# Attention weights turned by the vector engine, and a seven-product gate projection in another order

## The chip, the cores and the metric

One Trainium2 chip, of which the kernel uses one core. The core has a matrix engine (TensorE, PE in the profile, with its weight loads as PEld), a vector engine (VectorE, DVE), a scalar engine (ScalarE, ACT), a general engine (GpSimd, POOL) and a queue engine (SyncE, SP) that here issues nearly all DMAs. The metric is the device time of one execution in microseconds, smaller is better. Before the change it is 770.05 us (median of 3 runs, 769.61 to 771.47).

## What is computed

One layer of a hybrid decoder trunk for 256 tokens of width 1024, followed by a mixture of experts:

```
h = RMSNorm(x);  z = h @ W_in          # q/k/v, three gates of 1024 columns, pooling and RWKV columns
y_A = causal attention, 8 heads x 64   # branch A
y_B = RWKV-7 time mixing               # branch B, ends in a normalisation over each head
y_C = multi-scale causal pooling       # branch C
x  += (sum_b sigmoid(gate_b) * (y_b @ P_b)) @ W_out
x  += HierMoE(RMSNorm(x))              # top-2 of 8 experts in the best of 4 groups
out = RMSNorm(x)
```

The part that matters is the gates. For each of the three branches (C, A, B, in this order) `sigmoid(h @ W)` is needed with W of 1024 x 1024. The kernel takes W in two pieces of 512 columns, so there are six pieces: gC0, gC1, gA0, gA1, gB0, gB1. The experts' weights, 32 experts of 6 MB, are all read.

## The kernel before

Everything is float32. The program is written by hand for each engine. A plan of "fills" (names such as `gB1a`) says which PSUM bank each result of PE goes to. `full` counts closed fills, `drained` counts banks that have been read out. Each engine works strictly in its written order, and each wait in that order holds everything behind it.

The trunk comes first. After the projections, DVE, PE and ACT invert small triangular matrices for RWKV in five levels (lines 733 to 778 on PE, L1703 and L1664 on DVE). Then PE turns the attention weights of 8 heads (`pT`, L790: three 128x128 transposes a head into PSUM, copied back by ACT at L1344) and multiplies them with the values (`pv_pair`, L803 and L806). After that the order on PE is: X0, gate piece gC0, SA0, pool products, gC1, St, branch C, X1, gA0, SA1, gA1, Y0 and Y1, branch A, gB0, va, gg, gB1, branch B, the output product, and the router. Branch means the product of `y` with P (L866).

A gate piece is computed by a scheme of seven products instead of eight (`gate_half`, L841). h and the piece are each cut into 2 x 2 quarters, sums of quarters are formed (`x_sums` once, `weight_sums` and `last_weight_sum` for each piece, all on DVE), and seven products of four 128-row matmuls of 256 columns go to the banks a, b and d. ACT copies three running sums of bank a and one of bank d out in between (L1354), DVE adds them up (`combine`), and ACT takes the sigmoid (L1357). `part_full` counts products that are ready to be copied, `part_ok` the copies, `w_sum_ok` the weight sums.

Branch B needs `kt`, the normalised output of RWKV. ACT takes a square root (L1396), and DVE makes a reciprocal of 1024 columns (L1815), four more steps, and the product with gg (L1823). DVE's order there is: `combine(4)`, `last_weight_sum(5)`, the normalisation, `combine(5)`, `merge("B")`. The numbers 0 to 5 stand for gC0 to gB1. PE waits for the reads of gg0 and gg1 (L1823) ahead of branch B, and SP waits for the same reads ahead of the third quarter of the first expert weights (L393).

Trunk weights come into three slots of a ring. SP waits for the last product that used the slot, then issues the next piece (`trunk_piece`, L405). After the last pieces SP issues expert weights into every buffer that comes free, each with a wait on PE's progress, and reloads x into `x2` (L441) for the residual sum. The first expert product releases further buffers (`first_k0`, `first_done`). From then on SP refills a buffer whenever a group of expert products is done.

## Time and profile before

| | us |
|---|---|
| median of 3 runs | 770.05 |
| the profiled execution | 768.82 |
| span in its profile | 767.1 |
| PE busy | 606.2 (79%) |
| DVE busy | 220.8 (29%) |
| ACT busy | 117.1 (15%) |
| POOL busy | 36.3 (5%) |
| DMA moved | 245.80 MB |

The profile is of one execution. Its span is 1.7 us shorter than its own time, since the start and the end of the launch lie outside. A line such as L841 is a line of the kernel before. "Idle before" in a row is the time for which the engine stood still ahead of the instruction, and behind the arrow is what released it. The chain of waits leads from the end back to the start, and names at each moment the work on which the end depended.

### The profile page before, as it was taken

What the parts mean: (1) busy time and instruction counts of PE and PEld (TensorE: products, weight loads), DVE (VectorE), ACT (ScalarE), POOL (GpSimd) and SP (SyncE); (2) the same over time, 40 slices, a digit from 0 to 9 for tenths busy, and PEclk for the clock granted to TensorE, in tenths of its full rate; (3) what the DMA queues carried; (4) which work ended last, traced back from release to release, by engine and by line L of the source; (5) the groups of instructions that cost most, each with busy time, mean ns of one, the idle gap of its engine ahead of it and who ended that gap; (6) DMA issues with size and microseconds to landing.
All of it is one profiled execution on the core that took longest, in us unless ns stands there. A gap on an engine that the chain in (4) does not pass through costs nothing.

```text
span 767.1 us, 9624 instructions
## 1 busy us (share of the span) xinstructions
PE 606.2 (79%) x4103; PEld 350.8 (46%) x4103; DVE 220.8 (29%) x439; ACT 117.1 (15%) x276; POOL 36.3 (5%) x83
## 2 busy tenths in 40 slices
PE   7999999999999999998866566566466566566655
PEld 6888864988586774654232131132132122122112
DVE  1548467893434472254110010010001001001002
ACT  2324042443022221212000000000000000000002
POOL 8400002010000000000000000000000000000001
PEclk9999999999999999999988788778769769879888
DMA  9932350003443499989999999999999999999994
GB/s 372 392 110 110 111 218 3 4 1 110 172 158 109 129 395 428 422 316 442 420 431 436 431 435 427 429 434 434 432 427 432 434 434 431 427 431 436 435 420 199
DMA packets 16241, 245.80 MB, mean 320 GB/s; under 512 B 1744, under 2 KB 1744, under 8 KB 6864
## 3 DMA queue, kind: packets, MB, share of 16 engines
q1 hardware_dynamic: 16032, 245.05, 76.4%
q8 instruction: 25, 0.41, 0.2%
q10 hardware_dynamic: 144, 0.26, 0.1%
q14 instruction: 8, 0.07, 0.0%
q0 software_dynamic: 32, 0.00, 0.0%
HBM read 244.26 MB, written 1.05 MB: 320 GB/s over the span
## 4 chain that ended last, share of the span: by engine, by line
PE 58%; DMA 37%; DVE 2%; issue 1%; SPq 1%; ACT 0%; DVEq 0%
DMA ring<-in_exp_w_dram 34%; PE ps L619 11%; PE ps L841 9%; PE ps L1093 9%; PE ps L866 5%; PE ps L1148 4%; PE ps L984 4%; DMA ring<-in_last_quad_w_dram 3%; PE ps L733 1%; PE ps L758 1%; PE ps L628 1%; PE ps L747 1%; PE ps L717 1%; PE ps L1122 1%; PE ps L1066 1%
## 5 line engine op out<-in xcount | busy, mean ns | idle before, releaser
L1093 PE MATMUL ps<-ring,xg 128*32 128x512 f32 x468 | 125.7, 720 | 43.7 <-DMA arena<-in_exp_w_dram 43.7
L1093 PE MATMUL ps<-late,xg 128*32 128x512 f32 x224 | 63.2, 728 | 48.6 <-DMA ring<-in_exp_w_dram 48.6
L1995 DVE TENSOR_TENSOR hid<-silu,ps 128x512 f32<-128x512 f32 x8 | 5.5, 686 | 245.6 <-PE ps L1093 209.9
L1148 PE MATMUL ps<-ring,hidT 128*32 128x512 f32 x204 | 58.5, 709 | 16.6 <-DMA arena<-in_exp_w_dram 16.6
L1093 PEld LDWEIGHTS ps<-ring,xg 128*32 128x32 f32 x468 | 29.2, 130 | 90.4 <-DMA arena<-in_exp_w_dram 48.9
L619 PE MATMUL ps<-hT,ring 128*128 128x256 f32 x320 | 69.9, 380 | 0.1
L619 PEld LDWEIGHTS ps<-hT,ring 128*128 128x128 f32 x320 | 60.6, 190 | 9.4 <-issue 0.8
L1093 PEld LDWEIGHTS ps<-late,xg 128*32 128x32 f32 x224 | 15.4, 131 | 95.0 <-issue 74.2
L1093 PE MATMUL ps<-arena,xg 128*32 128x512 f32 x192 | 55.5, 744 | 0.0
L841 PE MATMUL ps<-ring,x_sum 128*128 128x256 f32 x192 | 44.4, 379 | 0.0
L1148 PE MATMUL ps<-late,hidT 128*32 128x512 f32 x96 | 26.8, 721 | 18.2 <-DMA ring<-in_exp_w_dram 18.2
L841 PEld LDWEIGHTS ps<-ring,x_sum 128*128 128x128 f32 x192 | 36.5, 190 | 5.0
L841 PE MATMUL ps<-ring,hT 128*128 128x256 f32 x144 | 34.2, 380 | 0.0
L1148 PE MATMUL ps<-arena,hidT 128*32 128x512 f32 x134 | 33.4, 678 | 0.9 <-DVE hidT L2000 0.9
L2003 DVE COPY y_rows<-ps 128x512 f32<-128x512 f32 x7 | 4.8, 692 | 90.6 <-PE ps L1148 90.6
L1211 PE MATMUL ps<-y_rows,selT 128*128 128x512 f32 x56 | 25.9, 605 | 5.7 <-DVE y_rows L2003 5.7
L1148 PEld LDWEIGHTS ps<-ring,hidT 128*32 128x32 f32 x204 | 13.5, 128 | 34.3 <-DMA arena<-in_exp_w_dram 17.2
L841 PEld LDWEIGHTS ps<-ring,hT 128*128 128x128 f32 x144 | 27.1, 190 | 4.1 <-issue 0.5
L984 PE MATMUL ps<-ring,gm 128*128 128x512 f32 (+1 forms) x80 | 28.5, 509 | 0.6 <-issue 0.6
L586 POOL DMA_DIRECT2D final_b<-in_final_norm_g_dram x1 | 0.8, 832 | 587.5 <-ACT small L1452 587.5
L1422 ACT ACTIVATE xg<-ps,shared_sb 128x128 f32<-128x128 f32 x28 | 8.0, 368 | 131.1 <-PE ps L1055 131.1
L1055 PE MATMUL ps<-selp,qk 128*128 128x128 f32 x224 | 26.3, 275 | 0.0
(365 smaller groups left out, 817.1 us busy)
## 6 DMA issues: line engine op xcount, KB each, us to landing
ring<-in_exp_w_dram SPq DMA_DIRECT2D x18, 4096.0 KB, 22.7
ring<-in_trunk_dram SPq DMA_DIRECT2D x18, 2048.0 KB, 8.4
late<-in_exp_w_dram SPq DMA_DIRECT2D x9, 4096.0 KB, 19.7
arena<-in_exp_w_dram SPq DMA_DIRECT2D x8, 4096.0 KB, 29.2
ring<-in_exp_w_dram SPq DMA_DIRECT2D x5, 2048.0 KB, 21.9
arena<-in_exp_w_dram SPq DMA_DIRECT2D x3, 2048.0 KB, 11.9
arena<-in_exp_w_dram SPq DMA_DIRECT2D x8, 512.0 KB, 11.2
late<-in_exp_w_dram SPq DMA_DIRECT2D x8, 512.0 KB, 12.0
```

The source lines that it names most:

```text
L619: mm = pe.matmul(b[:, i * T:(i + 1) * T], w[:, k, (c0 + i) * P:(c0 + i + 1) * P], rhs[:, k, :], start=(k == 0), stop=(k == nk - 1))
L628: mm = pe.matmul(b[:, i * T:(i + 1) * T], head_w(k, i), h_raw[:, k, :], start=(k == i == 0), stop=(k == KD - 1), skip_group_check=True)
L717: return pe.matmul(bank(f"sc{n}")[:, m * T:(m + 1) * T], (bt, kt)[m][rows, h // 2, c * P:(c + 1) * P], ar[rows, h // 2, c, :, :].rearrange ...
L733: mm = pe.matmul(b, hT[:, k, t * P:(t + 1) * P], w[:, k, :], start=(k == 0), stop=(k == KD - 1))
L841: mm = pe.matmul(b[:, 0:256], rows[:, k, :], weights[:, k, :], start=start and k == 0, stop=stop and k == 3, skip_group_check=True)
L866: mm = pe.matmul(b, y[:, k, t * P:(t + 1) * P], w[:, k, half * 512:(half + 1) * 512], start=(k == 0), stop=(k == CT - 1))
L984: mm = pe.matmul(b[:, 0:cols], mergedT[:, t, k * P:(k + 1) * P], w[:, k, c0 % BW:c0 % BW + cols], start=(k == 0), stop=(k == KD - 1))
L1055: mm = pe.matmul(ps[:, to, kk * P:(kk + 1) * P], x2[:, t, k * P:(k + 1) * P], selp[:, t, :, :].rearrange("p e c -> p (e c)"), start=(t == ...
L1093: mm = pe.matmul(ps[strip(e), 4 + g, :], xg[b][:, k, strip(e)], w, start=(k == 0), stop=(k == KD - 1))
L1148: mm = pe.matmul(ps[strip(e), 5 + n, :], hidT[:, k, strip(e)], w, start=(k == 0), stop=(k == HC - 1))
L1211: pe.matmul(ps[:, 2 * t + half, :], selT[b][:, t * P:(t + 1) * P], y_rows[:, half * 512:(half + 1) * 512], start=False, stop=False, skip_g ...
L1422: ins = a.activation(xg[b][:, k, :], ps[:, source, k * P:(k + 1) * P], ACT.Copy, scale=g2_rows[:, k:k + 1])
```

## The change

1. **Attention weights.** The 24 transposes on PE, and ACT's copies of them, are gone. DVE turns the weights with its own transpose of 32x32 blocks: 16 instructions of 32 partitions x 768 elements (`turn_weights`), spread over its order between pieces gC1 and gA0. The product with the values (`attention_values`) moves on PE from ahead of X0 to behind branch C.
2. **Product order.** The seven products now run in the order 2, 1, 3, 7, 6, 4, 5. One product goes to the second half of bank b, so ACT copies three sums and later a fourth. `last_weight_sum(n)` now writes over a quarter of the piece itself, and so waits until products 2 and 1 of the same piece are done (`part_full` at 3n + 1).
3. **Sums.** POOL makes the first three weight sums of gC0. DVE makes the others, each set at a later place of its order than before.
4. **Places.** Gates of the second 512 columns go to `blk(8)`. So part of an early expert load moves behind mT3. The reload of x moves up in SP's order to behind gB1.

```diff
-            for h in range(4):
-                pT(h)
-            pv_pair(0)
...
+                b = open_fill(f"g{br}{half}b")
+                product(b[:, 0:256], hT[:, 4:8, first], w[:, 4:8, 0:256], True, False)
+                a = open_fill(f"g{br}{half}a")
                 product(a, hT[:, 0:4, first], w[:, 0:4, 0:256], True, False).then_inc(s["part_full"], 1)
                 need("x_sum_ok", 4)
-                need("w_sum_ok", 4 * n + 1)
-                product(d, x_sum[:, 2], w_diff3, True, False).then_inc(s["part_full"], 1)
+                close_fill(f"g{br}{half}b", product(b[:, 256:512], x_sum[3], w[:, 4:8, 256:512], False, True))
                 need("w_sum_ok", 4 * n + 3)
...
+            need("probT_ok", 16)
+            wait_drained(pe, "av0", "av1")
+            attention_values(0)
+            attention_values(1)
             wait_drained(pe, "St")
...
+            wait_full(g, "av1")
+            n = PIECES.index("gC0")
+            g.wait_ge(loaded[slot_of(n)], trunk_loads(n))
+            w11, w12, w21, w22 = quarters(0)
+            nc.gpsimd.tensor_tensor(w12, w12, w11, ALU.subtract).then_inc(s["w_sum_ok"], 1)
...
+                nc.gpsimd.tensor_tensor(w_sum2, w22, w12, ALU.subtract).then_inc(s["w_sum_ok"], 1)
...
+            def last_weight_sum(n):
+
+                w21 = quarters(n)[2]
+                need("part_full", 3 * n + 1)
+                need("w_sum_ok", 4 * n + 3)
+                v.tensor_tensor(w21, w21, w_sum2, ALU.subtract).then_inc(s["w_sum_ok"], 1)
...
+            def turn_weights(query):
+                for key in range(0, P, 32):
+                    v.transpose(probT[key:key + 32, :, query:query + 32],
+                                prob_tiles[query:query + 32, :, key:key + 32]).then_inc(s["probT_ok"], 1)
...
-            def last_weight_sum(n):
-                if n:
-                    wait_full(v, f"g{'CAB'[(n - 1) // 2]}{(n - 1) % 2}d")
-                need("w_sum_ok", 4 * n + 3)
-                v.tensor_tensor(w_diff4, quarters(n)[2], w_sum2, ALU.subtract).then_inc(s["w_sum_ok"], 1)
...
                 trunk_piece(name)
+                if name == "gB1":
+                    sp.wait_ge(full, FULL["o1"])
+                    sp.dma_start(x2, x[0].rearrange("(t p) d -> p t d", p=P)).then_inc(s["x_again"], 16)
...
             first_quarter(2)
-            whole_dma(sp, early_place, early_in, 2, 0)
             part_dma(sp, early_half[0], half_in[0], 2, 1, 0, 2, 0)
+            trunk_piece("wo1")
+            rows_dma(sp, early_place[:, 1024:4096], early_in, 2, 0, 1, 4)
+            sp.wait_ge(full, FULL["gB1a"])
...
-            trunk_piece("wo1")
-            sp.wait_ge(full, FULL["gB1a"])
-            sp.dma_start(x2, x[0].rearrange("(t p) d -> p t d", p=P)).then_inc(s["x_again"], 16)
```

How the instructions move, engine by engine. On PE, behind the last level of the triangular inverse (L778), the kernel before has the transposes and the products with the values. `ident,gm` is a transpose of attention weights:

```order
L778 MATMUL ps<-arena 64x64 [waits turned,drained4]
L778 MATMUL ps<-arena 64x64 x3
L790 MATMUL ps<-ident,gm 128x128 [waits prob_ok,drained1]
L790 MATMUL ps<-ident,gm 128x128 x2
L790 MATMUL ps<-ident,gm 128x128 [waits prob_ok,drained2]
L790 MATMUL ps<-ident,gm 128x128 x2
```

The changed kernel has X0 there and then piece gC0:

```order
L798 MATMUL ps<-arena 64x64 [waits turned,drained4]
L798 MATMUL ps<-arena 64x64 x3
L812 MATMUL ps<-vn,arena 128x64 [waits drained5,vcen_ok]
L812 MATMUL ps<-vn,arena 128x64 x7
L824 MATMUL ps<-ring,hT 128x256 [waits drained1,loaded1]
L824 MATMUL ps<-ring,hT 128x256 x3
```

The transposes have no successor on PE. The products with the values stand behind branch C, with a wait for DVE's 16 transposes.

On DVE, between the weight sums of gB1 and the normalisation for branch B, the kernel before reads (the second row of L1754, L1756 and L1758 belongs to gB1, L1746 is its last weight sum, L1815 starts the normalisation):

```order
L1736 TENSOR_TENSOR ring<-ring 128x1024 [waits part_full,loaded2,merged_ok]
L1738 TENSOR_TENSOR ring<-ring 128x4x256 [waits w_sum_ok]
L1740 TENSOR_TENSOR ring<-ring 128x1024 [waits w_sum_ok]
L1754 TENSOR_TENSOR gm<-ps,ring 128x256 [waits full,part_ok]
L1756 TENSOR_TENSOR gm<-ring 128x256 [waits part_ok]
L1758 TENSOR_TENSOR gm<-ps,ring 128x256 [waits full]
L1746 TENSOR_TENSOR ring<-ring 128x1024 [waits w_sum_ok,full]
L1815 RECIPROCAL arena<-arena 128x1024 [waits ysq_ok,drained6,drained5,drained7,drained4]
```

The changed kernel has the same place in the program as follows (L1739 is the last weight sum, L1823 the reciprocal):

```order
L1727 TENSOR_TENSOR ring<-ring 128x4x256 [waits loaded2]
L1730 TENSOR_TENSOR ring<-ring 128x1024 [waits part_full,w_sum_ok]
L1732 TENSOR_TENSOR ring<-ring 128x1024 [waits w_sum_ok]
L1747 TENSOR_TENSOR gm<-ps,ring 128x256 [waits full,part_ok]
L1750 TENSOR_TENSOR gm<-ps,ring 128x256 [waits full,part_ok]
L1752 TENSOR_TENSOR gm<-ps,ring 128x256 [waits drained3]
L1753 TENSOR_TENSOR gm<-ring 128x256
L1739 TENSOR_TENSOR ring<-ring 128x4x256 [waits w_sum_ok,part_full]
L1823 RECIPROCAL arena<-arena 128x1024 [waits ysq_ok,drained6,drained5,drained7,drained4]
```

The last weight sum keeps its place ahead of the reciprocal, and its wait changes from `full` (bank d of the piece before, gB0) to `part_full` (product 1 of its own piece, gB1).

## Rows read from the trace of the kernel before

**Rows 1.** Stretches: start:end, length, busy by engine, TensorE clock, DMA share, GB/s.
```profile
155.00:206.00 51.00, 50.87 (x293) 38.74 (x292) 31.85 (x62) 14.48 (x35) 2.26 (x2) 1.00 0.23 83
...
337.00:340.00 3.00, 3.00 (x31) 1.83 (x29) 0.43 (x1) 0.63 (x2) 0.00 (x0) 1.00 0.07 26
...
375.00:754.00 379.00, 235.77 (x1616) 82.86 (x1608) 25.68 (x48) 16.29 (x41) 2.14 (x2) 0.81 1.00 431
```
**Rows 2.** Chain of waits: start, us, what; the attention part.
```profile
155.28 1.46 PE ps L790 x12
156.88 0.44 PE ps L803 x4
...
161.33 0.44 PE ps L806 x8
161.77 1.93 PE ps L828 x16
```
**Rows 3.** DVE in order of time: start, us, engine, line, what, idle before.
```profile
264.76 1.22 DVE L1746 TENSOR_TENSOR ring<-ring 128x1024 f32<-128x1024 f32 x1
269.85 6.55 DVE L1815 RECIPROCAL arena<-arena 128x1024 f32<-128x1024 f32 x1 [3.87 <-ACT arena L1396]
...
280.37 1.28 DVE L1823 TENSOR_TENSOR kt<-arena,ps 128x512 f32<-128x512 f32 x2
```
**Rows 4.** ACT in order of time: square root, then copies of gB1's first two products.
```profile
268.45 1.27 ACT L1396 ACTIVATE arena<-ps,small 128x512 f32<-128x512 f32 x2
271.32 0.38 ACT L1354 ACTIVATE ring<-ps 128x256 f32<-128x256 f32 x1 [1.60 <-PE ps L841]
273.05 0.38 ACT L1354 ACTIVATE ring<-ps 128x256 f32<-128x256 f32 x1 [1.34 <-PE ps L841]
```
**Rows 5.** Chain of waits from gB1 to the output product.
```profile
269.55 12.09 PE ps L841 x56
281.64 0.12 issue
281.76 10.54 PE ps L866 x24
...
304.35 0.57 issue
```
**Rows 6.** Stretches around stops of PE among the experts (columns as in rows 1).
```profile
562.30:568.00 5.70, 5.70 (x28) 1.48 (x32) 0.00 (x0) 0.00 (x0) 0.00 (x0) 0.50 0.96 414
...
576.70:581.40 4.70, 0.00 (x0) 0.00 (x0) 0.74 (x2) 0.00 (x0) 0.00 (x0) 1.00 0.99 425
581.90:585.10 3.20, 3.20 (x20) 0.85 (x16) 0.00 (x0) 0.00 (x0) 0.00 (x0) 0.50 1.00 430
...
744.90:746.70 1.80, 0.00 (x0) 0.00 (x0) 0.56 (x1) 0.00 (x0) 0.72 (x1) 1.00 0.90 382
```
**Rows 7.** DMA issues: engine, count, KB each, us from issue to landing.
```profile
qk<-in_x_dram SPq DMA_DIRECT2D x1, 1024.0 KB, 21.1
```
**Rows 8.** Groups of DVE's transposes: count, busy us, mean ns, idle before.
```profile
L1664 DVE STREAM_TRANSPOSE arena<-arena 128x256 f32<-128x256 f32 x20 | 7.4, 418 | 0.1
L1679 DVE STREAM_TRANSPOSE arena<-arena 32x128 f32<-32x128 f32 x8 | 2.4, 302 | 0.2
```
**Rows 9.** DVE in order of time, with POOL's one row of this stretch among them.
```profile
125.60 0.91 DVE L1694 COPY_PREDICATED arena<-level_mask,arena 64x256 f32<-64x256 int32 x2
...
127.25 1.29 DVE L1689 TENSOR_TENSOR arena<-ps,causal 128x512 f32<-128x512 f32 x2 [0.27 <-PE ps L717]
...
128.85 6.11 POOL L576 TENSOR_TENSOR gm<-gm,asum 128x512 f32<-128x512 f32 x4 [46.25 <-DVE asum L1687]
...
130.23 1.29 DVE L1689 TENSOR_TENSOR arena<-ps,causal 128x512 f32<-128x512 f32 x2 [1.53 <-PE ps L717]
131.56 1.68 DVE L1694 COPY_PREDICATED arena<-level_mask,arena 64x256 f32<-64x256 int32 x2
...
135.04 1.85 DVE L1703 COPY_PREDICATED arena<-level_mask,ps 128x256 f32<-128x256 int32 x4 [1.33 <-PE ps L758]
```

More of the change, by code:

```diff
@@ L209, in trunk_and_experts @@
         pool_a, pool_b = blk(13)[:, 0:T], blk(13)[:, T:2 * T]
-        gates, merged = [gm[:, n].rearrange("p k t -> p (k t)").rearrange("p (t d) -> p t d", t=TT) for n in (1, 0)]
-        mergedT = gates
-        x_sum = sb("x_sum", [P, 4, 4, P], over="qk")
+        gates = [place.rearrange("p (t d) -> p t d", t=TT) for place in (flat_gm[:, 0:1024], blk(8))]
+        merged = gm[:, 1].rearrange("p k t -> p (k t)").rearrange("p (t d) -> p t d", t=TT)
+        mergedT = merged
         sums = ring[:, 3 * PIECE:4 * PIECE]
-        w_diff3, w_sum2, w_diff4 = (sums[:, n * 1024:(n + 1) * 1024].rearrange("p (k c) -> p k c", k=4) for n in range(3))
-        part1, part7, part16, part165 = (sums[:, 3072 + n * 256:3072 + (n + 1) * 256] for n in range(4))
+        w_sum2, w_diff3 = (sums[:, n * 1024:(n + 1) * 1024].rearrange("p (k c) -> p k c", k=4) for n in range(2))
+        part1, part7, part16, part165 = (sums[:, 2048 + n * 256:2048 + (n + 1) * 256] for n in range(4))
+        x_sum_places = (sums[:, 3072:3584], sums[:, 3584:4096], level_mask[:].rearrange("p l x t -> p (l x t)")[:, 0:512],
+                        causal[:].rearrange("p m t -> p (m t)"))
+        x_sum = [place.rearrange("p (k t) -> p k t", k=4) for place in x_sum_places]
         y_attn, y_rwkv, y_pool = bt, kt, pz
@@ L324, in piece, with quarters @@
             return slot(slot_of(n))[:, 0:k * cols].rearrange("p (k c) -> p k c", k=k)
+        def quarters(n):
+            w = piece(f"g{'CAB'[n // 2]}{n % 2}")
+            return [w[:, k:k + 4, c:c + 256] for k in (0, 4) for c in (0, 256)]
         def trunk_loads(n):
@@ L909, in _, with attention_values @@
             branch("C", y_pool)
+            def attention_values(n):
+                b = open_fill(f"o{n}")
+                for i in range(2):
+                    h = 4 * n + 2 * i
+                    both = [(slice(64 * x, 64 * x + 64), slice((h + x) * DH, (h + x + 1) * DH), 3 * (h + x)) for x in range(2)]
+                    for rows, head, tile in both:
+                        pe.matmul(b[rows, i * T:i * T + P], va[:, 0, head], probT[:, tile, :], start=True, stop=True)
+                    for j in range(2):
+                        for rows, head, tile in both:
+                            mm = pe.matmul(b[rows, i * T + P:(i + 1) * T], va[:, j, head], probT[:, tile + 1 + j, :],
+                                           start=(j == 0), stop=(j == 1))
+                close_fill(f"o{n}", mm)
+            need("probT_ok", 16)
+            wait_drained(pe, "av0", "av1")
+            attention_values(0)
+            attention_values(1)
             wait_drained(pe, "St")
@@ L1341, in _ @@
                                   bank(name)[0:64, 0:256].rearrange("p (n t) -> p n t", n=4), ACT.Copy), name)
-            for h in range(H):
-                wait_full(a, f"pt{h}")
-                free(a.activation(probT[h % 4], bank(f"pt{h}")[:, 0:384], ACT.Copy), f"pt{h}")
-            for i in range(2):
-                move(bt[:, 2 * i:2 * i + 2, :].rearrange("p c t -> p (c t)"), f"o{i}")
             move(xs[0], "X0")
@@ L1376, in _ @@
             gate("C", 1)
+            for i in range(2):
+                move(bt[:, 2 * i:2 * i + 2, :].rearrange("p c t -> p (c t)"), f"o{i}")
             for parity, name in enumerate(("X1e", "X1o")):
@@ new lines, in last_weight_sum, with combine @@
+            def last_weight_sum(n):
[3 more added lines that the diff above has]
+                v.tensor_tensor(w21, w21, w_sum2, ALU.subtract).then_inc(s["w_sum_ok"], 1)
+            def combine(n):
+                br, half = "CAB"[n // 2], n % 2
+                name = f"g{br}{half}"
+                to = gates[half]
+                need("part_ok", 3 * n + 1)
+                wait_full(v, f"{name}b")
+                v.tensor_tensor(to[:, 0, 0:256], bank(f"{name}b")[:, 0:256], part1, ALU.add).then_inc(s["sum_ok"], 1)
+                need("part_ok", 3 * n + 3)
+                wait_full(v, f"{name}d")
+                free(v.tensor_tensor(to[:, 1, 0:256], bank(f"{name}d")[:, 0:256], part16, ALU.add), f"{name}d")
+                wait_drained(v, f"{name}a")
+                free(v.tensor_tensor(to[:, 0, 256:512], bank(f"{name}b")[:, 256:512], part165, ALU.add), f"{name}b")
+                v.tensor_tensor(to[:, 1, 256:512], part165, part7, ALU.add).then_inc(s["sum_ok"], 1)
```

172 lines of the change are left out of this document (67 added, 105 removed).

## The prediction

> **What bounds the kernel now.** I read three views in this order: the stretches, the chain of waits, and the engines in order of time around each wait that the change touches.
>
> The stretches show two halves. From the start of the attention part to the end of branch C (155 to 206 us) PE is busy 50.87 of 51.00 us and DVE 31.85 [rows 1]. So PE sets the time there, and DVE has 19 us to spare. From 375 to 754 us the DMA share is 1.00 at 431 GB/s and PE is busy 236 of 379 us. So there the DMA sets the time. Between the halves, from 337 to 340 us, the DMA share is 0.07: every buffer that was free has been filled, and SP waits for PE's first expert product. The end is therefore the moment at which PE reaches that product, plus the bytes that remain. The change leaves those bytes alone. What it does to PE ahead of the first expert product goes one to one into the span, and what it does to transfers ahead of it is worth nothing, unless PE waits for one of them.
>
> The chain of waits shows where PE is held in its half. At gB1 it ends one piece at 281.64 and starts branch B at 281.76, when the last read of gg is done [rows 5, 3]. DVE's normalisation, from 269.85 to 281.65 (280.37 + 1.28), ends just as PE needs it. Nothing is left in hand at this place. Later PE stops for 0.57 us at 304.35, in the output product. The x reload takes 21.1 us to land [rows 7], and wo1 stands just ahead of it in SP's queue. I take this stop as the landing of wo1.
>
> **The transposes on PE.** The attention part lies on PE from 155.28 to 161.77, so 6.49 us [rows 2]. The products with the values in it are 8 pieces of 0.36 to 0.44 us, together 3.30 us. They stay, behind branch C. The 24 transposes, 3.19 us, go. Everything that PE alone paces comes 3.19 us earlier. ACT's eight copies go too, and ACT is busy 14.48 of 51 us in that stretch, so nothing comes of that.
>
> **DVE's transposes.** 16 new instructions of 768 columns. Rows of the same operation give 302 ns for 128 columns on 32 partitions and 418 ns for 256 on 128 [rows 8], so 0.9 ns a column and 186 ns fixed, or 0.88 us for 768, an extrapolation. The other bound is 6 times the short instruction, 1.81 us. I take 0.88 us, since both rows lie on it within their fixed part, and 14.1 us in all. With 31.85 us busy that is 46 of 51 us, less about 3.7 us of sums given to POOL. It fits, but not with much in hand. In gC1 the last weight sum stands behind combine(0), three sums and four transposes. Laid out from where DVE ends its levels with the durations of before, 1.22 us a sum [rows 3] and 1.73 us from one product to the next [rows 4], it ends about 1.3 us before PE's sixth product of gC1, which needs it. At 0.88 us nothing waits. At 1.81 us these four take 3.7 us more, and PE would wait about 2.4 us at the sixth product of gC1, and again for the eight that stand behind.
>
> **POOL's three sums.** POOL scales 3072 columns of attention weights in 6.11 us, from 128.85 to 134.96 [rows 9], and its three sums have as many columns. They would run from about 135 to 141 us. gC0 needs them some 20 us later, so their own time is covered. The question is what they do to DVE, whose five levels of copies and transposes pace PE there. Two copies with both inputs in SBUF took 0.91 us without POOL and 1.68 us beside it. A product with one input in PSUM took 1.29 us for two either way. The copies of the levels (1.85 us for four) have their data in PSUM and only the mask in SBUF, as the product has. So I cost it at nothing. The other end is that they slow as the first kind does: 8 copies meet POOL, each 0.39 us longer, less DVE's pauses of 0.58 us a level, so about 1.9 us.
>
> The Trainium skill (SBUF — State Buffer, Who interferes with whom) says that a vector instruction with two SBUF inputs and a GpSimd instruction that reads SBUF exclude each other, and that one with at most one SBUF input is left alone. By that rule too the term is 0. Whoever reads the mask and the old output as two SBUF inputs gets the 1.9 us.
>
> **Product order, and the wait that is added.** For five pieces the new wait costs nothing, as DVE has nothing urgent behind it. For gB1 it has. The last weight sum of gB1 now waits for products 2 and 1 of gB1, and behind it in DVE's order stands the whole normalisation, for which branch B, SP's next quarter of expert weights and so the DMA wait.
>
> - Before, this sum ran at 264.76, during gB0, and the reciprocal waited for ACT's square root, done at 269.72 [rows 3, 4].
> - ACT starts its copy of gB1's second product at 273.05 [rows 4]. In the new order that is the moment at which products 2 and 1 are done. Less 3.19 us: 269.86.
> - The sum takes 1.22 us and about 0.04 us to the next instruction: 271.12.
> - From the reciprocal to the last read of gg DVE takes 11.80 us (269.85 to 281.65): 282.92. PE starts 0.11 us later: 283.03.
> - PE has finished gB1 at 281.64 - 3.19 = 278.45. It stands still for 4.6 us.
>
> Branch B starts at 283.03 instead of 281.76: 1.27 us later than before. The 3.19 us are spent, and more.
>
> **The clock after the stop.** PE works at its full level, 2.4 GHz, through all of the first half [rows 1]. After a stop of 4.9 us (576.6 to 581.5) its clock was at 0.50, so 1.2 GHz, for at least 3.2 us of work [rows 6]. The stop before 562.3 was followed by 5.7 us at 0.50. The stop from 744.8 to 746.8 did not lower it. A stop of 4.6 us is near 4.9, so I take it that the clock falls. Half of the time at the low level is lost: 1.6 to 2.9 us, and I take 2.2 us. The bound below is 0, no fall.
>
> **Weights wo1 and the x reload.** In the new order wo1 has 3 MB ahead of it behind the wait for gg instead of 5.75 MB, and the reload of x, 1 MB, goes into the time before, where DMA idles. PE arrives later too. The 0.57 us at 304.35 go. The bound the other way is 0. The other moved loads are issued with PE's progress and needed far later.
>
> **The sum.** +1.27 (branch B starts later) + 2.2 (clock) - 0.57 (wo1) = +2.9 us. The profiled execution took 768.82 us, which gives 771.7 us. It stands 1.2 us below the median of the runs shown, 770.05 us, so a median comes out at 772.9 us.
>
> **The rivals.**
>
> 1. The same stop, but the clock stays up: +1.27 - 0.57 = +0.7 us, 770.8 us. For it speaks that 4.6 us is shorter than the 4.9 us that the trace shows with a fall; against it that only a stop of 2.0 us stayed without one.
> 2. Faster: the stop at branch B does not come, and both gains stay: -3.19 - 0.57 = -3.8 us, 766.3 us. The place is the last weight sum of gB1. It decides only if that sum has ended by 266.5 us (269.72 - 3.19), when ACT's square root is done. That is 3.3 us before gB1's second product ends, so only a product that is done far earlier than ACT's copy tells, or a shorter normalisation, would bring it.
> 3. DVE's transposes are slow (from about 1.2 us each on, four of them use up the 1.3 us at gC1): PE waits there some 2 us, on top of the forecast: 775 us. The short row speaks for it, the two rows together against.
> 4. POOL slows the levels: +1.9 us on top: 774.8 us. For it speaks the doubled copy beside POOL, against it the product with one PSUM input.
> 5. The change does nothing that can be measured because PE was not the bound of its half: against it stands 50.87 of 51.00 us. I give it no chance of its own.
>
> **How the numbers follow.** Forecast 0.50, rival 1 0.20, rival 2 0.10, rival 3 0.11, rival 4 0.09. The forecast's own range is 2.3 to 3.6 us more (the clock's 1.6 to 2.9), so 772.3 to 773.7 us, and some 0.4 us of scatter beside. The range from 769.5 to 775.5 us takes in rivals 1, 3 and 4 nearly whole and leaves out the faster case and the far end of rival 3. A change of this kernel can be told from none at about 0.3%, 2.3 us. Slower by more than that: rivals 3 and 4 and most of the forecast (the limit of 772.4 us lies near its lower end), 0.60. Within: rival 1 and the rest of the forecast, 0.29. Faster: 0.11.
>
> **What would show it.** In the profile after, PE has no row with `ident,gm` before branch B, and X0 starts at about 155.3 us. gB1 ends near 278.5 us. DVE's reciprocal starts near 271.1 us with idle time ahead of the last weight sum that ends on PE's gate product. PE has a stop of 4 to 5 us ahead of branch B, and the granted clock falls to 0.50 there or shortly after. DMA's second half looks as before and starts about 2.9 us later. I am wrong if the reciprocal starts near 266.5 us, if the clock stays at 1.00, if PE stops inside gC0 or gC1, or if the level loop (134 to 151 us) has become longer.

## The result and the profile after

The changed kernel takes 772.27 us (median of 15 runs, 771.85 to 773.26) where the kernel before, in the same series, takes 770.76 us (15 runs, 769.61 to 773.23). The ratio is 1.0025, 95% interval 1.0017 to 1.0032. In a second series it was 1.0034 (1.0021 to 1.0046). So it is slower by 1.9 to 2.6 us. Both intervals leave out 1, but one ratio lies under and one over the 0.3% at which the prediction drew the line between slower and no change. The forecast was 772.9 us. The profiled execution took 772.96 us, with a span of 771.1 us.

The stretches, with the columns of [rows 1], show three things. PE is as busy as before in the attention part, DVE has gone from 31.85 to 44.75 us there, and behind 282 us the mean clock is 0.94:

```profile
155.00:206.00 51.00, 50.96 (x302) 39.07 (x300) 44.75 (x81) 12.34 (x29) 2.83 (x2) 1.00 0.30 107
...
282.00:337.00 55.00, 52.30 (x178) 29.68 (x179) 16.82 (x40) 9.25 (x22) 0.00 (x0) 0.94 0.90 357
...
375.00:758.00 383.00, 242.17 (x1632) 84.89 (x1630) 26.65 (x51) 16.29 (x41) 2.14 (x2) 0.81 1.00 431
```

In the kernel before, that middle stretch ran wholly at 1.00:

```profile
282.00:337.00 55.00, 53.32 (x193) 30.33 (x193) 17.62 (x52) 8.94 (x21) 0.00 (x0) 1.00 1.01 415
```

The last row of the changed kernel answers to the third of [rows 1]: DMA share 1.00 at 431 GB/s, as before. The second half is the same, only later. The chain of waits of the changed kernel (start, us, what) answers to [rows 5]:

```profile
267.41 3.47 PE ps L824 x16
270.87 0.02 issue
270.90 0.04 DVE ring L1739
...
271.13 0.91 issue
272.04 6.55 DVE arena L1823
...
282.55 0.70 DVE kt L1831
283.25 0.69 issue
283.94 13.52 PE ps L850 x24
```

PE makes the first two products of gB1, numbers 2 and 1 in the scheme (267.41 to 270.87). Only then comes DVE's last weight sum (L1739), behind it the reciprocal and the rest of the normalisation, and only then branch B. DVE and PE in order of time (start, us, engine, line, what, idle before and its releaser) show the same from both sides:

```profile
264.76 0.42 DVE L1753 TENSOR_TENSOR gm<-ring 128x256 f32<-128x256 f32 x1
270.90 1.22 DVE L1739 TENSOR_TENSOR ring<-ring 128x1024 f32<-128x1024 f32 x1 [5.72 <-PE ps L824]
272.04 6.54 DVE L1823 RECIPROCAL arena<-arena 128x1024 f32<-128x1024 f32 x1
...
283.94 13.52 PE L850 MATMUL ps<-ring,kt 128*128 128x512 f32 x24 [4.45 <-DVE kt L1831]
```

DVE waits 5.72 us for a PE product, and PE then waits 4.45 us for DVE. ACT's square root had been done since 268.55:

```profile
267.28 1.27 ACT L1396 ACTIVATE arena<-ps,small 128x512 f32<-128x512 f32 x2
```

And this is the clock around the stop (columns of [rows 1]; the granted clock is the number before the DMA share):

```profile
280.00:282.00 2.00, 0.00 (x0) 0.00 (x0) 1.97 (x5) 0.00 (x0) 0.00 (x0) 1.00 0.67 268
282.00:283.00 1.00, 0.00 (x0) 0.00 (x0) 0.96 (x2) 0.00 (x0) 0.00 (x0) 1.00 0.01 4
283.00:284.00 1.00, 0.06 (x1) 0.09 (x1) 1.00 (x3) 0.00 (x0) 0.00 (x0) 0.56 0.00 0
284.00:286.00 2.00, 2.00 (x3) 0.97 (x4) 1.26 (x4) 1.25 (x4) 0.00 (x0) 0.50 0.52 90
286.00:288.00 2.00, 2.00 (x3) 0.79 (x3) 0.00 (x0) 0.47 (x2) 0.00 (x0) 0.50 1.00 397
288.00:290.00 2.00, 2.00 (x4) 0.68 (x3) 0.00 (x0) 0.00 (x0) 0.00 (x0) 0.52 1.04 422
290.00:292.00 2.00, 2.00 (x6) 0.95 (x5) 1.27 (x2) 0.00 (x0) 0.00 (x0) 1.00 1.04 434
```

The clock stands at 0.50 (1.2 GHz) for the first 6.0 us of branch B, from 283.94 to about 289.9. Its first 24 matmuls take 13.52 us instead of 10.54.

Absolute times in two profiles can't be compared directly, since the first product of the kernel took anything from 8.75 to 10.16 us in fourteen profiles (why, the last section shows). So the two kernels are set against each other stage by stage, each with two profiles (the second ones are after_again and before_again below):

| stage, us | before | after | difference | forecast |
|---|---|---|---|---|
| start to first matmul of the levels | 133.86, 135.09 | 134.72, 134.81 | +0.3 (scatter) | 0 |
| from there to the start of X1 | 72.48, 72.48 | 69.37, 69.64 | -3.0 | -3.19 |
| from X1 to branch B | 75.42, 75.42 | 79.85, 79.85 | +4.4 | +4.46 |
| first 24 matmuls of branch B | 10.54, 10.54 | 13.52, 13.43 | +2.9 | +2.2 |
| output product to the choice of the experts | 39.67, 39.60 | 38.87, 38.87 | -0.8 | -0.57 |
| from there to the end | 430.55, 430.39 | 430.19, 429.92 | -0.4 | 0 |

The sum is +3.5 us, +3.2 without the first row. The forecast of the third row is 3.19 + 1.27. Between the fourth and the fifth row lie 4.58 us in all four profiles. The -0.4 us of the last row has no cause that was tested: over all fourteen profiles this stage took 429.9 to 431.3 us.

### The profile page after: what moved, and what is told of

Its sections match the earlier page's. It is cut to its first block, busy times and chain, and to the rows that moved or that the text cites. A ratio compares the mean times of both kernels' runs of the same rounds, so it can differ in the third digit from the quotient of the medians.

```text
span 771.1 us, 9594 instructions
## 1 busy us (share of the span) xinstructions
PE 609.0 (79%) x4079; PEld 350.4 (45%) x4079; DVE 234.6 (30%) x458; ACT 114.0 (15%) x268; POOL 41.0 (5%) x86
## 4 chain that ended last, share of the span: by engine, by line
PE 57%; DMA 37%; DVE 4%; issue 1%; SPq 1%; ACT 0%; DVEq 0%
DMA ring<-in_exp_w_dram 33%; PE ps L639 11%; PE ps L1096 9%; PE ps L824 8%; PE ps L850 6%; PE ps L1151 5%; PE ps L987 4%; DMA ring<-in_last_quad_w_dram 3%; PE ps L753 1%; PE ps L778 1%; PE ps L648 1%; PE ps L767 1%; PE ps L737 1%; PE ps L1125 1%; DVE arena L1823 1%
## 5 line engine op out<-in xcount | busy, mean ns | idle before, releaser
L1096 PE MATMUL ps<-ring,xg 128*32 128x512 f32 x468 | 124.1, 712 | 42.3 <-DMA arena<-in_exp_w_dram 42.3
L1096 PE MATMUL ps<-late,xg 128*32 128x512 f32 x224 | 61.6, 712 | 46.7 <-DMA ring<-in_exp_w_dram 46.7
L1151 PE MATMUL ps<-ring,hidT 128*32 128x512 f32 x204 | 62.0, 747 | 18.2 <-DMA arena<-in_exp_w_dram 18.2
L1151 PE MATMUL ps<-late,hidT 128*32 128x512 f32 x96 | 28.5, 760 | 18.2 <-DMA ring<-in_exp_w_dram 18.2
L1151 PE MATMUL ps<-arena,hidT 128*32 128x512 f32 x134 | 35.2, 708 | 0.9 <-DVE hidT L2008 0.9
L1058 PEld LDWEIGHTS ps<-selp,qk 128*128 128x128 f32 x224 | 25.6, 192 | 0.2 <-DVE selp L1918 0.2
L1151 PEld LDWEIGHTS ps<-late,hidT 128*32 128x32 f32 x96 | 7.4, 136 | 36.7 <-issue 36.7
```

Source lines behind the costliest of these rows:

```text
L1058: mm = pe.matmul(ps[:, to, kk * P:(kk + 1) * P], x2[:, t, k * P:(k + 1) * P], selp[:, t, :, :].rearrange("p e c -> p (e c)"), start=(t == ...
L1096: mm = pe.matmul(ps[strip(e), 4 + g, :], xg[b][:, k, strip(e)], w, start=(k == 0), stop=(k == KD - 1))
L1151: mm = pe.matmul(ps[strip(e), 5 + n, :], hidT[:, k, strip(e)], w, start=(k == 0), stop=(k == HC - 1))
```

## The experiments

Theory: the added wait lets DVE start its normalisation too late, which costs what PE's transposes gave, and the stop lowers the clock, which makes the kernel slower. Rivals: the low clock has another cause; the end is set by DMA alone; the loss lies in the levels (POOL) or in DVE's transposes. Ratios are to the kernel before, which ran beside each series.

**1. The wait taken away: own_place.** The last sum of gB1 writes to 1024 columns of gm that are free by then.

```diff
+        w_diff4 = flat_gm[:, 1024:2048].rearrange("p (k c) -> p k c", k=4)
...
-                close_fill(f"g{br}{half}d", product(d, hT[:, 4:8, second], w[:, 4:8, 0:256], False, True))
+                close_fill(f"g{br}{half}d", product(d, hT[:, 4:8, second], w_diff4 if n == 5 else w[:, 4:8, 0:256], False, True))
...
-                need("part_full", 3 * n + 1)
+                if n < 5:
+                    need("part_full", 3 * n + 1)
                 need("w_sum_ok", 4 * n + 3)
-                v.tensor_tensor(w21, w21, w_sum2, ALU.subtract).then_inc(s["w_sum_ok"], 1)
+                v.tensor_tensor(w_diff4 if n == 5 else w21, w21, w_sum2, ALU.subtract).then_inc(s["w_sum_ok"], 1)
```

> The changed kernel, but the last weight sum of gB1 goes to 1024 columns of gm that nobody uses after the attention weights are turned, so it waits for no product of gB1. Theory (the added wait is what the change loses by): the sum runs at about 265.1 us, ahead of the normalisation; the reciprocal then waits for ACT's square root, done at 268.56 in the changed kernel's trace, instead of starting at 272.04. The last read of gg ends 11.8 us after it, at 280.4; PE has finished gB1 at 279.5 and stands still for 1.0 us instead of 4.4. Branch B starts at 280.5 instead of 283.94 (-3.4 us), and its clock does not fall (-3.0 us): 6.4 us less than the changed kernel, 765.9 us, against 770.8 before. Rival A (the low clock has another cause, the work of branch B itself): only -3.4 us, 768.9 us. Rival B (the wait is harmless because the DMA of the second half sets the end by itself): the same time as the changed kernel, 772.3 us.

Measured: 766.13 us, where 765.9 was expected; ratio to before 0.9952 (0.9935 to 0.9969). PE's row ahead of branch B in this kernel:

```profile
279.98 5.39 PE L851 MATMUL ps<-ring,kt 128*128 128x512 f32 x12 [1.09 <-DVE kt L1833]
```

And the stretch behind it:

```profile
282.00:284.00 2.00, 2.00 (x6) 0.84 (x5) 0.24 (x1) 0.52 (x2) 0.00 (x0) 1.00 1.01 406
```

The stop is 1.09 us, and the clock stays at 1.00. One wait less turns a loss of about 2 us into a gain of 3.7 us. Rivals A and B fall.

**2. Half the wait: first_signal.** The sum waits for product 2 alone.

```diff
-                product(b[:, 0:256], hT[:, 4:8, first], w[:, 4:8, 0:256], True, False)
+                mm = product(b[:, 0:256], hT[:, 4:8, first], w[:, 4:8, 0:256], True, False)
+                if n == 5:
+                    mm.then_inc(s["w21_read"], 1)
...
-                need("part_full", 3 * n + 1)
+                if n == 5:
+                    need("w21_read", 1)
+                else:
+                    need("part_full", 3 * n + 1)
```

> The changed kernel, but the last weight sum of gB1 waits for gB1's product 2 alone (it is the one that reads the weights that the sum overwrites), by a signal of its own, and not for product 1 behind it. One product takes 1.73 us. The sum starts at about 269.2 us instead of 270.90, branch B at 282.2 instead of 283.94, and PE stands still for 2.7 us instead of 4.4. Theory: -1.7 us; and if a stop of 2.7 us is short enough to leave the clock at 1.00, another -3.0 us, 767.6 us in all; if the clock falls after it, 770.6 us. I hold the second for a little likelier, since the trace of before has a stop of 2.0 us without a fall and stops of 4.9 us with one. Rival (the end is set by DMA alone): 772.3 us.

Measured: 770.19 us, ratio 0.9997 (0.9984 to 1.0009), near the 770.6 us of the case with a fall. The stretches around the stop:

```profile
280.00:281.00 1.00, 0.00 (x0) 0.00 (x0) 1.00 (x2) 0.00 (x0) 0.00 (x0) 1.00 0.47 188
281.00:282.00 1.00, 0.65 (x1) 0.30 (x2) 0.91 (x3) 0.39 (x2) 0.00 (x0) 0.83 0.02 8
282.00:283.00 1.00, 1.00 (x3) 0.45 (x2) 0.67 (x2) 0.45 (x3) 0.00 (x0) 0.50 0.73 86
```

And PE in order of time:

```profile
281.35 12.23 PE L852 MATMUL ps<-ring,kt 128*128 128x512 f32 x24 [2.72 <-DVE kt L1836]
```

After a stop of 2.72 us the clock fell. The 24 matmuls took 12.23 us, 1.69 more than at the full clock. The ratio lies 0.0028 under that of the changed kernel, so 2.2 us. The traces give 3.0: 1.7 us less of stop and 1.3 us less of low clock.

**3. The stop filled with work: filled_stop.** Branch B starts no earlier, but PE is not idle ahead of it.

```diff
+            b = open_fill("pB0")
+            for k in range(10):
+                pe.matmul(b[:, 0:256], hT[:, k % 8, 0:P], hT[:, k % 8, :], start=True, stop=True)
             wait_drained(pe, "gg0", "gg1")
```

> The changed kernel with 10 more products of 256 columns on PE between gB1 and branch B, whose results nobody reads; at 0.43 us each they fill 4.3 of the 4.4 us in which PE stood still there. Branch B can start no earlier than before (283.9 us). Theory (the clock falls because PE stands still, and the fall costs 3.0 us at branch B): the granted clock stays at 1.00, the first 24 matmuls of branch B take 10.5 us instead of 13.5, and the kernel is 3.0 us faster than the changed one: 769.3 us. Rival (the low clock is worth little, because DMA or DVE holds PE in the output part anyway): between 771.5 and 772.3 us. If the products run over the stop, it loses up to 0.5 us of that.

Measured: 770.27 us, 1.0 over the expected 769.3; ratio 0.9989 (0.9977 to 1.0). PE in order of time, the filling products and branch B:

```profile
279.82 4.48 PE L975 MATMUL ps<-hT 128*128 128x256 f32 x20
284.44 10.54 PE L850 MATMUL ps<-ring,kt 128*128 128x512 f32 x24
```

From X1 to branch B it is 79.86 us, as in the changed kernel (79.85), and the 24 matmuls are back at 10.54 us. The ratios to before (1.0025 and 0.9989) differ by 0.0036, so 2.8 us of 770 (3.0 expected; the two intervals leave about 1 us either way). The 24 matmuls give 2.98 us from the traces. That is the clock alone, separated from the stop.

**4. The wait alone, in the kernel before: before_wait.**

```diff
+                if n == 5:
+                    need("part_full", 4 * n + 2)
                 need("w_sum_ok", 4 * n + 3)
                 v.tensor_tensor(w_diff4, quarters(n)[2], w_sum2, ALU.subtract).then_inc(s["w_sum_ok"], 1)
```

> The kernel before, with one wait more: its last weight sum of gB1 also waits for gB1's second product, as in the changed kernel. Nothing else differs. Theory: the sum starts at 273.1 us instead of 264.76, the reciprocal at 274.35 instead of 269.85, and branch B at 286.25 instead of 281.76 (+4.5 us), after a stop of PE of 4.6 us; the clock falls there (+3.0 us as in the changed kernel); the wait of 0.57 us in the output product goes, since PE comes to it later. Together +6.9 us, 777.7 us. Rival A (the clock stays up): +4.5 us, 775.3 us. Rival B (the wait costs nothing, and what the change loses lies in the levels or in DVE's transposes): 770.8 us.

Measured: 776.23 us, ratio 1.0073 (1.0058 to 1.0089), so +5.6 us where +6.9 was expected. PE at branch B, and the stretch behind its stop (the clock is back at 1.00 from 292.4 on):

```profile
287.40 12.97 PE L866 MATMUL ps<-ring,kt 128*128 128x512 f32 x24 [4.51 <-DVE kt L1825]
```

```profile
287.40:292.20 4.80, 4.80 (x6) 2.15 (x7) 0.90 (x3) 1.30 (x4) 0.00 (x0) 0.50 0.78 281
```

By the trace the mechanism is as expected: from X1 to branch B 79.81 us (+4.4), the 24 matmuls 12.97 us (+2.4, less than the 3.0 that I had carried over), and no stop in the output product (-0.8). These make +6.0. In the kernel before, this one wait costs more than the whole change does.

**5. wo1 behind more loads: wo1_later** (own_place with 6.25 MB ahead of wo1).

```diff
-                if name == "gB1":
-                    sp.wait_ge(full, FULL["o1"])
-                    sp.dma_start(x2, x[0].rearrange("(t p) d -> p t d", p=P)).then_inc(s["x_again"], 16)
...
-            trunk_piece("wo1")
             rows_dma(sp, early_place[:, 1024:4096], early_in, 2, 0, 1, 4)
...
             rows_dma(sp, borrowed[2][:, 1024:1536], down3_in, 2, 3, 0, 0.5)
+            sp.dma_start(x2, x[0].rearrange("(t p) d -> p t d", p=P)).then_inc(s["x_again"], 16)
+            trunk_piece("wo1")
```

> The kernel of the first experiment, but with the loads behind the wait for gg nearly in the order of the kernel before: 6.25 MB, the reload of x among them, stand ahead of wo1 (5.75 MB in the kernel before, 3 MB in the changed one). In the kernel before wo1 was waited for at 309.51, 27.8 us after the loads began at 281.74. Theory (that stop was the landing of wo1): here the loads begin at 279.97; with 0.5 MB more at 431 GB/s wo1 lands at about 309.0, and PE wants it 12.0 us after the output product's start at 295.27, at 307.3: a stop of 1.7 us, 767.8 us against 766.1. Rival (the stop of 0.57 us before was something else): 766.1 us.

Measured: 768.54 us (767.8 expected), ratio 0.9984 (0.9974 to 0.9995), by the ratios 2.5 us over own_place. PE in the output product:

```profile
306.04 13.97 PE L986 MATMUL ps<-ring,gm 128*128 128x512 f32 x32 [2.06 <-issue]
```

The stop is back where the kernel before had 0.57 us, and longer. In own_place and in the changed kernel there is none. The traces have the landings too: the last part of wo1 lands at 304.82 us in the kernel before, where PE goes on at 304.92, and at 305.95 here, where PE goes on at 306.04. In own_place it lands at 295.20 and PE wants it at 302.41. So the stop is wo1's landing.

The expectation above has wrong times in its working. PE waited for wo1 until 304.92 in the kernel before, not 309.51, which is 23.2 us after the loads began, and in own_place it wants wo1 7.3 us after the start of the output product at 295.10. With these the same working gives a landing at 304.4 against 302.4, a stop of 2.0 us, near the 2.06 measured; that the expected 1.7 came near as well is because both times were about 5 us late.

The stop costs a little more than it shows: from the output product to the choice of the experts this kernel takes 41.16 us against 38.87, so 2.29 us for a stop of 2.06. In the kernel before it was 0.80 for 0.57.

**6. Eight transposes ahead of the sum of gC1 instead of four: eight_turns** (own_place, otherwise the same).

```diff
             turn_weights(0)
-            last_weight_sum(1)
             turn_weights(32)
+            last_weight_sum(1)
```

> The kernel of the first experiment, but DVE makes eight transposes of 32x768 instead of four ahead of the last weight sum of gC1; the number of instructions is the same. In its trace the sum ends at 180.55 and PE begins the product that needs it at 182.2, so 1.65 us are in hand, and four transposes take 3.96 us. Theory (this was the price of slow transposes in my prediction): the sum ends at 184.5, PE stands still for 2.3 us in gC1, and all that follows is 2.3 us later: 768.4 us. Rival (PE makes the stop good later, for instance since DVE is then no longer behind at branch B): 766.1 to 767.3 us.

Measured: 769.47 us (768.4 expected), ratio 0.9992 (0.9983 to 1.0001), by the ratios 3.1 us over own_place. PE in gC1:

```profile
184.82 1.99 PE L825 MATMUL ps<-ring,hT 128*128 128x256 f32 x8 [2.31 <-DVE ring L1741]
```

PE waits 2.31 us at the product, the amount foreseen, and the time rises by at least as much. So the 1.65 us in hand at this place are real, and beyond them DVE's transposes hold PE, which is the mechanism of my rival 3.

**7. POOL's sums back on DVE: dve_sums** (own_place).

```diff
             wait_full(v, "av1")
             x_sums()
+            weight_sums(0)
```

and POOL's three sums left out.

> The kernel of the first experiment, but DVE makes the first three weight sums of gC0 again, behind the sums of x; POOL makes none. They take 3.7 us of DVE. The last weight sum of gC0, which ended at 164.7, ends at 168.4, while PE wants it at 166.5: a stop of 1.9 us there. Theory (POOL's sums cost the levels nothing and take 3.7 us off DVE): 766.1 + 1.9 = 768.0 us, the levels as long as in the other runs. Rival (POOL's reads slow DVE in the levels, and this is where the changed kernel has lost 0.5 us against the profile of before): the levels 0.5 us shorter or more, 767.5 us or less.

Measured: 768.48 us (768.0 expected), ratio 0.9983 (0.9974 to 0.9992), by the ratios 2.4 us over own_place, with a stop of 1.40 us in gC0.

```profile
168.97 1.99 PE L815 MATMUL ps<-ring,hT 128*128 128x256 f32 x8 [1.40 <-DVE ring L1731]
```

The row shows 1.40 us, but the delay is the 1.9 us expected: from the start of X0 to this product it is 12.44 us here and 10.53 in own_place. The sums on POOL are worth their move. What they do to the levels is in the changed kernel's own trace: POOL's three sums, and DVE's copies of the levels.

```profile
135.91 2.38 POOL L593 TENSOR_TENSOR ring<-ring 128x1024 f32<-128x1024 f32 x1
138.36 2.37 POOL L595 TENSOR_TENSOR ring<-ring 128x1024 f32<-128x1024 f32 x1
140.81 2.36 POOL L597 TENSOR_TENSOR ring<-ring 128x1024 f32<-128x1024 f32 x1
...
135.91 1.85 DVE L1703 COPY_PREDICATED arena<-level_mask,ps 128x256 f32<-128x256 int32 x4 [1.33 <-PE ps L778]
...
139.65 1.85 DVE L1703 COPY_PREDICATED arena<-level_mask,ps 128x256 f32<-128x256 int32 x4 [0.58 <-PE ps L778]
...
143.38 1.85 DVE L1703 COPY_PREDICATED arena<-level_mask,ps 128x256 f32<-128x256 int32 x4 [0.58 <-PE ps L778]
...
147.11 1.38 DVE L1703 COPY_PREDICATED arena<-level_mask,ps 128x256 f32<-128x256 int32 x3 [0.58 <-PE ps L778]
148.79 0.45 DVE L1703 COPY_PREDICATED arena<-level_mask,ps 128x256 f32<-128x256 int32 x1 [0.30 <-PE ps L778]
```

Four copies take 1.85 us beside POOL, just as in [rows 9] without it, and the first four levels begin 3.73 us apart (135.91, 139.65, 143.38, 147.11). They do so in all fourteen profiles, with POOL's sums and without. What is longer lies behind: in the fourth and fifth level DVE finds its last copy late in some profiles (here at 148.79), since PE paused for 0.1 to 0.6 us, with "issue" as what ended the pause. POOL's last sum had ended by then, at 143.17. From their first matmul to the work behind them the levels took 21.35 to 22.68 us (middle 22.1) in ten profiles with POOL's sums, and 21.35, 21.35, 21.68 and 22.22 us in the four without. The ranges overlap, and the pauses stand in before_wait too, which has no sums on POOL. So POOL does not slow DVE's copies while it works. Where the late pauses come from stays open.

**8. The reciprocal earlier: early_root, and early_sum on top of it.** In own_place PE still waits 1.09 us for a reciprocal that waits for the square root.

```diff
-    plan += [("gB0b", 0), ("gB0d", 0), ("gB0a", 0), ("va0", 1), ("va1", 1)]
+    plan += [("va0", 1), ("va1", 1), ("gB0b", 0), ("gB0d", 0), ("gB0a", 0)]
...
             last_weight_sum(4)
+            link(v.reciprocal(blk(13), blk(13)))
             weight_sums(5)
             combine(4)
             last_weight_sum(5)
-            link(v.reciprocal(blk(13), blk(13)))
```

The diff is shortened: PE's va0 and va1 and ACT's square root move ahead of gB0 in their own orders in the same way.

> The kernel of the first experiment (last weight sum of gB1 in a place of its own), and besides the variance product of the group norm, its square root on ACT and the reciprocal on DVE go ahead of the last three products of gB0: PE makes va0 and va1 before gB0, ACT takes the square root there, and DVE the reciprocal (6.55 us) right behind the last weight sum of gB0. In the trace of the first experiment PE ends gB1 at 278.9 and stands still for 1.1 us, since the reciprocal waits for the square root until 267.98. Here the reciprocal runs from about 258 to 265, and DVE has weight sums, combine and the rest of the normalisation done by about 276. Theory: no stop ahead of branch B, -1.1 us, 765.0 us. Rival (DVE's later combine of gB0 holds PE at gB1's banks or at its third product): some 1 to 2 us more instead, 766 to 768 us.

Measured: 765.83 us (765.0 expected), ratio 0.9948 (0.9935 to 0.9961), which can't be told from own_place's 0.9952. No stop at branch B, but a new one of 0.54 us behind DVE's combine:

```profile
269.25 1.99 PE L825 MATMUL ps<-ring,hT 128*128 128x256 f32 x8 [0.54 <-DVE gm L1752]
```

From X1 to branch B it is 76.05 us against 76.49: 0.44 us of the hoped 1.1, with a part of the rival. early_sum makes the first weight sum of gB1 ahead of the last one of gB0:

```diff
+            w11, w12, _, _ = quarters(5)
+            m = PIECES.index("gB1")
+            v.wait_ge(loaded[slot_of(m)], trunk_loads(m))
+            v.tensor_tensor(w12, w12, w11, ALU.subtract).then_inc(s["w_sum_ok"], 1)
             last_weight_sum(4)
```

> The kernel with the early reciprocal, and besides DVE makes the first weight sum of gB1 (1.24 us, it needs only the loaded weights) before the last one of gB0, where DVE waited 4.09 us for PE. In the trace of the early reciprocal DVE's combine of gB0 ends its second step at 269.20, and PE waited 0.54 us for the bank that it frees (269.25), in the second product of gB1. Theory: the combine comes 1.24 us earlier and that stop goes: -0.5 us against the kernel with the early reciprocal. Rival: no change.

Measured: 764.68 us, ratio 0.9927 (0.9911 to 0.9944), so 5.6 us less than before, or 5.1 by the medians. From X1 to branch B it is 75.24 us, 0.8 less than in early_root where 0.5 was expected, and PE has no stop there. The stages show no more than this 0.8 us of difference from early_root; the ratios, whose intervals overlap, show 1.6. By its median this is the quickest version.

**9. Second profiles: own_again, after_again, before_again.** The three kernels, unaltered, side by side on one chip.

> The kernel of the first experiment (last weight sum of gB1 in a place of its own) once more, beside the changed kernel and the kernel before in the same call. Theory: 6.2 us less than the changed kernel and 4.6 us less than before. Where the traces have spread so far is outside the change: the head product at the start took 8.75 to 9.64 us, and the five levels 21.35 to 22.68 us from their first matmul to X0.

> The changed kernel, unaltered, for a second profile and a comparison with the others in one call. Theory: PE stands still for 4.4 us ahead of branch B again, and the granted clock falls to 0.50 there again; 772.3 us, 1.5 us over before. In its first profile the first 24 matmuls of branch B took 13.5 us, in the one with a stop of 2.7 us 12.2, in the kernel before with the added wait 13.0: so I expect 12.2 to 13.6, against 10.5 at the full clock.

> The kernel before, unaltered, for a second profile. Its first profile took 768.82 us, 2 us under the median of its runs. Theory (that profile was one of the quick ones, with a head product of 8.76 us and no pause in the levels): a second one shows one or both longer, a first expert product later than 338.60 by 1 to 2 us, and the same stop of some 0.6 us for wo1. Rival (the 2 us lie behind the first expert product): the same times up to there.

Measured: own_again 766.42 us (0.9956, 0.9941 to 0.9972), after_again 772.45 us (1.0034), before_again 769.80 us in its one run, before 769.77 us. So own_place is 6.0 us quicker than the changed kernel where 6.2 was expected, and 3.4 us quicker than before where 4.6 was expected; the changed kernel is 2.6 to 2.7 us over before where 1.5 was expected. The kernel before had a lower median in this series (769.77 us against 770.76 and 770.88). The stop and the fall repeat, as PE's row and the stretches of after_again show:

```profile
284.30 13.43 PE L850 MATMUL ps<-ring,kt 128*128 128x512 f32 x24 [4.45 <-DVE kt L1831]
```

```profile
282.00:284.00 2.00, 0.00 (x0) 0.00 (x0) 1.97 (x3) 0.00 (x0) 0.00 (x0) 0.82 0.06 25
284.00:286.00 2.00, 1.70 (x2) 0.84 (x3) 1.57 (x5) 0.88 (x3) 0.00 (x0) 0.50 0.36 47
```

And up to the output product the second profile of before differs from the first in the first product alone (10.01 us against 8.76); its stop at wo1 is there again:

```profile
5.02 10.01 PE L628 MATMUL ps<-arena 128*128 128x256 f32 x32 [5.02 <-DVE arena L1511]
...
306.08 13.97 PE L984 MATMUL ps<-ring,gm 128*128 128x512 f32 x32 [0.50 <-issue]
```

## Why the prediction was right or wrong

**The transposes on PE (-3.19).** Right in kind, and near in size: -3.0. The products that stayed took 2.78 us behind branch C and not 3.30, where nothing stands between them any more; I had not counted that. The levels, 0.5 to 0.8 us longer, gave it back.

**DVE's transposes (0.88 us each, nothing waits).** They took 0.97 us, and 0.99 us from one to the next:

```profile
175.93 3.96 DVE L1770 STREAM_TRANSPOSE probT<-gm 32x768 f32<-32x768 f32 x4
```

So the line through the two short shapes [rows 8] was 10% low, and far from the bound of 1.81. Nothing waited. The sum of gC1 ended 1.65 us before it was needed, where I had laid out 1.3. Experiment 6 priced the step beyond.

**POOL's sums (0).** DVE's copies kept their 1.85 us, so the reason held. One of my signs of being wrong did come, a longer level loop, by 0.5 us. But it became longer behind POOL's sums and not beside them (experiment 7), so it does not speak for rival 4. The Trainium skill (SBUF — State Buffer, Who interferes with whom) says that a DVE instruction with two SBUF inputs contends with a GpSimd instruction that reads SBUF, and that one with at most one SBUF input, outside the modes that use both pairs of ports, does not. The trace agrees on both sides, the copies of the levels being the second kind. The first kind are DVE's sums of x, with both inputs in SBUF. Two took 1.53 and 1.41 us beside POOL's copy, the one ahead of them and the one behind took 0.69:

```profile
156.03 2.89 POOL L603 COPY arena<-arena 64x1024 f32<-64x1024 f32 x2 [12.86 <-DVE arena L1679]
...
155.89 0.69 DVE L1715 TENSOR_TENSOR ring<-hT 128x512 f32<-128x512 f32 x1
156.50 1.53 DVE L1716 TENSOR_TENSOR level_mask<-hT 128x512 f32<-128x512 f32 x1
```

The durations of POOL's sums I had too short: 2.37 us each, not some 2.0, which cost nothing.

**The added wait (+1.27 on top of the 3.19).** Right: from X1 to branch B +4.4 against 4.46. The reciprocal began at 272.04 and PE at 283.94. With the start 0.86 us later than in the profile of before, and the levels 0.5 us longer, that is 270.7 and 282.6 on the scale of my 271.1 and 283.0. Experiments 1, 2 and 4 show that the wait alone does it.

**The clock (+2.2).** The fall came, but this is the term that was mis-sized: 2.98 and 2.89 us, at and over the upper end of 1.6 to 2.9. I had halved the times that the trace of before showed at the low level, 3.2 and 5.7 us, and taken the middle; here the clock stayed low for 5.8 and 6.0 us of work. The halving itself was right. Branch B worked at 0.50 for 3.4 us in first_signal, 4.9 in before_wait, 5.8 in after_again and 6.0 in the changed kernel, and its 24 matmuls lost 1.69, 2.43, 2.89 and 2.98 us, half of that each time. What can't be read from the stop is how long the clock stays low: the stops were 2.72, 4.51, 4.45 and 4.45 us, so the loss does not simply grow with them.

**wo1 (-0.57).** Right in cause (experiment 5), and 0.8 us in size: in three profiles the stop there cost 0.23 us more than its idle time.

**The sum and the median.** The terms made +2.9. In the traces the same terms make +3.6 us, and +3.2 with the last stage, without the start's scatter. The ratios say +1.9 and +2.6. The step from the profiled execution to a median was the weak one: I set the forecast 1.2 us above the profile's own time, by a median of three runs. The first profile of before (768.82 us) was a quick one, 1.9 us under the median of 15 runs, 770.76. Had I known that median, the same step would have given 773.7 us, 1.4 too many. So it is in part luck that the forecast of 772.9 us lies only 0.6 us over the measured 772.27: the time before was 0.7 us higher than I had it, and the rise 1.0 to 1.4 us smaller by the medians and the first ratio. In the second series profile and median of before agree (769.80 and 769.77 us), and there the two profiles differ by 3.0 us and the ratio says 2.6. Runs of before spread from 768.1 to 773.2 us, and the medians of its series from 769.8 to 770.9. The first product's scatter is part of that; the rest no profile shows. Only two executions of the changed kernel have a profile, so whether the clock costs 2.9 us in all of them is not shown.

**The rivals.** Rival 1 (the clock stays up) is excluded by the rows of both profiles. Rival 2 named the right place and the right condition: with the sum done before the square root the kernel gains 3.4 to 3.7 us, where I had 3.8. Rival 3's mechanism exists, beyond 1.65 us. Rival 4 is refuted for the copies, and the levels keep their pace while POOL sums.

## What to carry to other kernels

A sum that overwrites its own input in place saves a buffer and adds a wait for whoever still reads that input. What counts is not the waiting instruction but the 12 us of work queued behind it on the same in-order engine. Before accepting such a wait, follow the queue to the next thing that another engine needs. If the wait can't be avoided, wait for the last reader alone: in first_signal this took 1.7 us off the stop. And price a stop of PE twice, once for its length and once for the clock behind it. A stop of 1.09 us cost no clock here, and from 2.7 us on each cost it; between 1.8 and 2.4 us it went either way (next section).

## What was not expected of the hardware

- In the trunk the clock fell after a stop of 2.72 us, and not after stops of 2.31 us (eight_turns) and 2.06 us (wo1_later). But that is no limit. All fourteen profiles have a stop of PE at the same place near the end, where PE has stopped for 0.82 us just before and waits for the last expert weights. There the clock fell after stops of 1.77 us (own_again), 1.96 (first_signal) and 1.98 (before_wait), and after those of 2.71 to 3.25 us, and it stayed at 1.00 after stops of 2.07 us (the kernel before, [rows 6]), 2.27, 2.33 and 2.35. So between 1.8 and 2.4 us the length of the stop alone does not tell. These falls cost nothing in the end, as DMA sets the time there. own_again, PE's row and the stretch behind the stop:

```profile
744.02 4.99 PE L1171 MATMUL ps<-late,hidT 128*32 128x512 f32 x48 [1.77 <-DMA late<-in_last_quad_w_dram]
```

```profile
744.10:746.70 2.60, 2.60 (x20) 0.94 (x24) 0.00 (x0) 0.00 (x0) 0.00 (x0) 0.50 0.96 404
```

- The first product took 8.75 to 10.16 us in fourteen profiles of nearly the same start. PE has no gap in it, so it does not wait for loads. Its matmuls run at half the rate at first, 0.45 us each, and then at 0.22 us. before_again, with a product of 10.01 us:

```profile
5.02 5.91 PE L628 MATMUL ps<-arena 128*128 128x256 f32 x13 [5.02 <-DVE arena L1511]
```

```profile
10.73 4.30 PE L628 MATMUL ps<-arena 128*128 128x256 f32 x19
```

  The change comes where the profile's first record of the clock begins, at 1.00: 8.28 us in the kernel before, 10.80 in before_again, 8.27 to 11.10 in all. Each product less half of the time that it ran until then is 7.12 to 7.14 us. So the scatter is that of the moment at which the full rate comes. With 1.4 us it is as large as most terms of this study, so two profiles are compared by stages and not by absolute times.
- PE pauses of 0.1 to 0.6 us in the fourth and fifth level come and go from run to run, with "issue" as what ended them.
